# The first block's Down projection as seven block products

## The edit

Down is now computed in a 2 x 2 block form: the weights as A (two halves of the inner dimension x two halves of the outputs) and `hid` as B (two halves of the inner dimension x two halves of the tokens), in seven products of 11 steps with 128x512 operands. Each step is 12 matmuls. Of the four weight combinations, S1 and S2 are made on GpSimd, S3 and S4 on VectorE; VectorE makes the four combinations of `hid`, and adds each product straight into the quarters of `x2T` that it belongs to. Weights come raw in blocks of 128x512, twelve buffers deep; the reload of `hid` is issued from ScalarE's queue. The last four steps of the last product run output by output.

The norm behind Down: `acc` is multiplied with ones at full width, root and reciprocal are taken of 128x1044, and `sd2` is used in place of the spread in PSUM. The second tile of the next block, A0+1, is split in this block already. At the start of gate and up the b21 operand comes earlier, the spread of the norm comes one product later and the wait for its copy in SBUF later still; the second pair's weights are loaded and rounded earlier.

```diff
@@ order of the products
+DOWN = (("A11", "B11"), ("A12", "B21"), ("S3", "T3"), ("S1", "T1"), ("S2", "T2"), ("S4", "B22"), ("A22", "T4"))
+DSTEPS = KH * len(DOWN)
+RAW_OF = {"A11": ("A11",), "A12": ("A12",), "A22": ("A22",), "S3": ("A11", "A21"), "S1": ("A21", "A22"), "S2": ("A11",), "S4": ("A12",)}
+RAW_SLOTS = 12
+STEP_SLOTS = 4
+TWIST = 4
@@ norm_total, k == 2 (VectorE)
+                for n, cols in enumerate((slice(0, BANK), slice(BANK, TP))):
+                    dve.wait_ge(N["sd"], pieces_upto(1) + n + 1)
+                    dve.reciprocal(sd2[:, cols], sd2[:, cols]).then_inc(N["r"], 2)
@@ loads (SyncE)
-                sp.wait_ge(S["keep_st"], 16 + 16 * KD)
-                sp.wait_ge(S["op_lo"], 7 * HALF)
+                sp.wait_ge(S["x_st"], 32)
+                sp.wait_ge(S["op_lo"], 8)
                 load_pair(1)
...
+                for n in range(4, len(RAWS)):
+                    load_down(n)
@@ GpSimd
-                for j, s in ((0, S1), (1, S3)):
-                    pool.wait_ge(S["gs_used"], used(NF - 1, s))
-                    split(pool, DOWN0 + j, j, DOWN0 // 2 + 1, DOWN0 + j - 2)
-                with pool.Fori(UP0 // 2 + 1, TILES // 2) as i:
-                    split_pair(i)
-
-                split(pool, A0, 0, TILES // 2 + 1, A0 - 2)
+                def combine_down(q):
+
+                    name, k = DOWN[q // KH][0], q % KH
+                    if name == "S1":
...
+                        pool.tensor_tensor(weight_source(q), raw_tile(raw_at(q, "A21")), raw_tile(raw_at(q, "A22")), ALU.add).then_inc(S["dw_sum"], 1)
+                    elif name == "S2":
...
+                        pool.tensor_tensor(weight_source(q), weight_source(q), raw_tile(raw_at(q, "A11")), ALU.subtract).then_inc(S["dw_sum"], 1)
+
+                for q in range(DSTEPS):
+                    if q + 1 < DSTEPS:
+                        combine_down(q + 1)
+                    pool.wait_ge(S["dw_hi"], q + 1)
+                    pool.tensor_tensor(d_lo[q % STEP_SLOTS][:, :], weight_source(q), d_hi[q % STEP_SLOTS][:, :], ALU.subtract).then_inc(S["dw_lo"], 1)
+                    if q == DP4 * KH + 5:
+                        pool.wait_ge(S["dw_lo"], DP4 * KH + 1)
+                        split(pool, A0, 0, A0 // 2 + 1, A0 - 2)
+                    if q == DP4 * KH + 8:
+                        split(pool, A0 + 1, 1, A0 // 2 + 1, A0 - 1)
@@ ScalarE
-                act.activation(rs_wide[:, :], wide(6, T1), ACT.Copy).then_inc(S["rs_b"], 1)
+                act.activation(rs_wide[:, :], wide(2, T1), ACT.Copy).then_inc(S["rs_b"], 1)
...
+                    act.activation(d_hi[q % STEP_SLOTS][:, :], weight_source(q), ACT.Copy).then_inc(S["dw_hi"], 1)
...
+                    act.activation(o_hi[q % STEP_SLOTS][:, :], operand_source(q), ACT.Copy).then_inc(S["do_hi"], 1)
...
+                for n, (cols, sums) in enumerate(((slice(0, BANK), bank(5)), (slice(BANK, TP), wide(6, TP - BANK)))):
+                    act.wait_ge(N["ss"], 4 + n)
+                    act.activation(sd2[:, cols], sums, ACT.Sqrt, scale=1.0 / D, bias=eps[:, :]).then_inc(N["sd"], 1)
@@ VectorE
+                def rest_values(q):
+
+                    dve.wait_ge(S["do_hi"], q + 1)
+                    dve.tensor_tensor(o_lo[q % STEP_SLOTS][:, :], operand_source(q), o_hi[q % STEP_SLOTS][:, :], ALU.subtract).then_inc(S["do_lo"], 1)
+
+                def difference(name, k, a, b):
+
+                    dve.tensor_tensor(hid_block(T_HOME[name], k), hid_block(a, k), hid_block(b, k), ALU.subtract).then_inc(S["dn_t"], 1)
...
+                for q in range(2, DSTEPS):
+                    s, k = divmod(q, KH)
+                    rest_values(q)
+                    if q + 1 < DSTEPS:
+                        combine_weights(q + 1)
+                    combine_values(s, k)
+                    p, late = divmod(k - 3, 2)
+                    if s and p >= 0 and not late:
+                        add_product(s - 1, p)
@@ TensorE
                 for s in range(PRODUCTS):
                     if s == S3:
                         norm_sum(pe, 1)
-                    if s == S4:
-                        norm_spread(pe, 1)
+                    if s == A22:
+                        pe.wait_ge(N["r"], 2 * pieces_upto(1))
+                        pe.wait_ge(S["gs_out"], out_of(0, "s"))
+                        spread(sq[0], 1, 2).then_inc(N["ss"], 1)
                     product(0, s)
...
+                    for q, (w, src) in enumerate(((d_hi, o_hi), (d_hi, o_lo), (d_lo, o_hi))):
+                        last = mm(down_bank(s, p), w[j][:, p * P:(p + 1) * P], src[j][:, :], start=(k == 0 and q == 0), stop=(k == KH - 1 and q == 2))
...
+                for q in range(DSTEPS - TWIST):
+                    operands_ready(q)
+                    for p in range(HALF):
+                        last = down_step(q // KH, q % KH, p)
+                    last.then_inc(S["dn_used"], 1)
+                operands_ready(DSTEPS - 1)
+                for p in range(HALF):
+                    for k in range(KH - TWIST, KH):
+                        last = down_step(DP4, k, p)
+                last.then_inc(S["dn_used"], 1)
+                pe.wait_ge(N["acc"], 2 * (KD + 1) + CREDIT)
+                mm(bank(5), ones[:, :], acc[:, 0:BANK], start=True, stop=True).then_inc(N["ss"], 1)
+                mm(bank(6), ones[:, :], acc[:, BANK:T1], start=True, stop=True)
+                mm(bank(7, TP - T1), ones[:, :], acc[:, T1:TP], start=True, stop=True).then_inc(N["ss"], 1)
```

More of the change, by code:

```diff
@@ L44 @@
 UP0 = W_OUT0 + KD
-DOWN0 = UP0
-TILES = DOWN0 + NF
+TILES = UP0
 OUT_ORDER = [c for q in range(HALF) for c in (q, HALF + q)]
@@ L53 @@
 EVICT = "v s c22 w u1 c11 g0 c12 g1 hid1 c21 u0 hid0".split()
-KEPT = 4
+STAY = range(2, 6)
+KH = NF // 2
+DOWN = (("A11", "B11"), ("A12", "B21"), ("S3", "T3"), ("S1", "T1"), ("S2", "T2"), ("S4", "B22"), ("A22", "T4"))
+DSTEPS = KH * len(DOWN)
+RAW_OF = {"A11": ("A11",), "A12": ("A12",), "A22": ("A22",), "S3": ("A11", "A21"), "S1": ("A21", "A22"), "S2": ("A11",), "S4": ("A12",)}
+RAWS = [(s * KH + k, name, k) for s, (w, _) in enumerate(DOWN) for k in range(KH) for name in RAW_OF[w]]
+RAW_SLOTS = 12
+STEP_SLOTS = 4
+TWIST = 4
+DP1, DP2, DP7, DP5, DP6, DP3, DP4 = range(7)
+ADDS = (2, 1, 1, 1, 2, 1, 1)
 HEADS = 8
@@ L474, in build @@
         S.update(first_sems)
+        dw_lds = [nc.alloc_semaphore(name=f"dw_ld{j}") for j in range(RAW_SLOTS)]
         xin_lds = [sem(f"xin_ld{j}") for j in range(NT)]
@@ L719, in product_bank, with down_bank, hid_block, t_done @@
             return bank((PRODUCTS * i + s) % 8)
-        def down_bank(d):
-            return 2 * ((d + 1) % 4)
+        def down_bank(s, p):
+            return bank((2 + HALF * (s % 2) + p) % 8)
+        def hid_block(name, k):
+            return hid[:, k + KH * (int(name[1]) - 1), (int(name[2]) - 1) * BANK:int(name[2]) * BANK]
+        T_HOME = {"T1": "B11", "T2": "B11", "T3": "B12", "T4": "B21"}
+        T_COUNT = {"T1": 0, "T3": KH, "T2": 2 * KH, "T4": 3 * KH}
+        def t_done(name, k):
+            return T_COUNT[name] + k + 1
+        def raw_at(q, name):
+            return RAWS.index((q, name, q % KH))
+        def raw_tile(n):
+            return hid_block("B11", RAWS[n][2]) if RAWS[n][0] >= DP4 * KH else d_raw[n % RAW_SLOTS][:, :]
+        def wait_raw(engine, q, name):
+            n = raw_at(q, name)
+            engine.wait_ge(dw_lds[n % RAW_SLOTS], 16 * (n // RAW_SLOTS + 1))
+        def weight_source(q):
+            name = DOWN[q // KH][0]
+            if name in ("S1", "S2", "S4"):
+                return hid_block("B12", q % KH)
+            return raw_tile(raw_at(q, RAW_OF[name][0]))
+        def operand_source(q):
+            name = DOWN[q // KH][1]
+            return hid_block(T_HOME.get(name, name), q % KH)
+        def added(s, p=HALF - 1):
+            return HALF * sum(ADDS[:s]) + ADDS[s] * (p + 1)
+        def stored_before(i):
+            return len([f for f in range(i % 2, i, 2) if f not in STAY])
         def mix_gain(c):
@@ L838, in load_pair, with load_down @@
                     sp.dma_start(gu_raw[i % 2][:, :, :, :], A["gate_up"][i]).then_inc(S[f"gu_ld{i % 2}"], 16)
-                def load_hid(first, last):
-                    for f in range(first, last):
-                        sp.dma_start(hid[:, f, :], hid_keep[:, f, :]).then_inc(S["hid_ld"], 16)
+                def load_down(n):
+                    q, name, k = RAWS[n]
+                    if n >= RAW_SLOTS:
+                        sp.wait_ge(S["dw_lo"], RAWS[n - RAW_SLOTS][0] + 1)
+                    elif n >= 4:
+                        sp.wait_ge(S["gs_used"], used(NF - 1, (A11, S2, S1, S3)[n // 2 - 2]))
+                    if q >= DP4 * KH:
+                        sp.wait_ge(S["dn_t"], t_done("T4", k))
+                        sp.wait_ge(S["do_lo"], DP6 * KH + k + 1)
```

(195 more changed lines are left out.)

91 lines of the change are left out of this document (64 added, 27 removed).

## What the kernel has to compute

```python
x = x + mix @ w_out[l]
h = rms_norm(x, g_ffn[l])
x = x + (jax.nn.silu(h @ w_gate[l]) * (h @ w_up[l])) @ w_down[l]   # w_down: 2816 x 1024
# second block: x gets meta tokens (1040 in all), then
u = rms_norm_2(h, g_mix[layer])
z = jnp.einsum('bld,df->blf', u, w_in[layer])
```

## The kernel as it stood

| | |
|---|---|
| median of 3 runs | 3392.05 us (3387.78 to 3392.68) |
| profiled execution, its own time | 3388.14 us |
| its span in the profile | 3386.3 us |
| TensorE matmul (PE) busy | 3217.8 us, 95% |
| VectorE (DVE) busy | 1649.5 us, 49% |
| ScalarE (ACT) busy | 1126.6 us, 33% |
| GpSimd (POOL) busy | 992.5 us, 29% |
| mean granted TensorE clock | 0.975 of full speed |

### One profiled run, no edit

How to read it: one execution, slowest core, us unless ns; L and a number is a source line. 1 busy time by engine, 2 the same in 40 slices (tenths; PEclk the granted TensorE clock), 3 DMA queues, 4 the chain that set the end, 5 groups by cost and what they waited for, 6 DMA issues and landing times.

```text
span 3386.3 us, 51779 instructions
## 1 busy us (share of the span) xinstructions
PE 3217.8 (95%) x20325; PEld 2841.0 (84%) x20325; DVE 1649.5 (49%) x2795; ACT 1126.6 (33%) x2100; POOL 992.5 (29%) x672
## 2 busy tenths in 40 slices
PE   7999989899999998999999899999999999789997
PEld 5677767688887887999999799998999999679997
DVE  4555556655554545666666723255455044522223
ACT  3433333333322213555555621155455111300002
POOL 3112223787772323222222133200000222012222
PEclk9999999999999998999999999999999999889998
DMA  4011112122234112000000012100000121468988
GB/s 155 26 32 32 32 63 87 63 87 75 81 107 173 45 45 93 20 20 26 20 20 20 14 44 82 65 25 26 23 23 20 69 95 62 175 216 308 318 307 292
DMA packets 80577, 294.90 MB, mean 87 GB/s; under 512 B 11298, under 2 KB 16226, under 8 KB 77200
## 3 DMA queue, kind: packets, MB, share of 16 engines
q1 hardware_dynamic: 69744, 251.92, 21.2%
q0 software_dynamic: 6160, 18.63, 2.2%
q10 hardware_dynamic: 4496, 21.90, 1.6%
HBM read 239.39 MB, written 47.70 MB: 85 GB/s over the span
## 4 chain that ended last, share of the span: by engine, by line
PE 55%; DVE 3%; issue 2%; ACT 1%; DMA 0%; POOL 0%; POOLq 0%; SPq 0%; DVEq 0%; ACTq 0%
PE PS L630 14%; PE PS L3003 7%; PE PS L3425 7%; PE PS L618 5%; PE PS L3188 4%; PE PS L3455 3%; PE PS L3067 3%; PE PS L3034 3%; PE PS L3264 3%; PE PS L3229 2%; PE PS L3068 0%; PE PS L3016 0%; PE PS L3201 0%; DVE where L2855 0%; PE PS L3265 0%
## 5 line engine op out<-in xcount | busy, mean ns | idle before, releaser
L652 POOL CAST w_hi<-ring 128x1024 fp32r<-128x1024 f32 x130 | 137.9, 1061 | 1547.8 <-PE PS L630 436.0
L654 POOL TENSOR_TENSOR w_lo<-ring,w_hi 128x1024 fp32r<-128x1024 f32 x130 | 333.2, 2563 | 10.5
L2142 ACT ACTIVATE EA<-EA,small_sb 128x1040 f32<-128x1040 f32 x144 | 166.8, 1158 | 192.5 <-DVE small_sb L2545 192.2
L2545 DVE CUSTOM_DVE_ANT_0 EA<-PS,biasH,low_a 128x1024 f32<-128x1024 f32 x128 | 163.5, 1278 | 56.4 <-PE PS L3034 56.4
L3003 PE MATMUL PS<-u_hi,w_hi 128*128 128x348 f32 x504 | 173.5, 344 | 0.0
L3003 PE MATMUL PS<-u_lo,w_hi 128*128 128x348 f32 x504 | 162.1, 322 | 0.0
L3003 PE MATMUL PS<-u_hi,w_lo 128*128 128x348 f32 x504 | 161.9, 321 | 0.0
L1563 DVE TENSOR_TENSOR hid_lo<-hid,hid_hi 128x1024 fp32r<-128x1024 f32 x44 | 95.0, 2200 | 121.7 <-ACT hid_hi L1213 121.7
L1647 PE MATMUL PS<-u_hi,w_hi 128*128 128x512 f32 x352 | 147.2, 418 | 3.0 <-POOL w_lo L654 2.3
L630 PE MATMUL PS<-u_hi,w_hi 128*128 128x348 f32 (+1 forms) x552 | 131.2, 342 | 13.1 <-POOL w_lo L654 7.4
L3067 PE MATMUL PS<-Va,PTa 128*128 128x128 f32 (+1 forms) x1152 | 139.9, 275 | 0.0
(11 more groups left out here) (479 smaller groups left out, 8260.2 us busy)
## 6 DMA issues: line engine op xcount, KB each, us to landing
ring<-in_stream SPq DMA_DIRECT2D x130, 512.0 KB, 3.5
w_gate_sb<-in_w_gate SPq DMA_DIRECT2D x64, 512.0 KB, 6.6
w_up_sb<-in_w_up SPq DMA_DIRECT2D x64, 512.0 KB, 7.0
w_down_sb<-in_w_down SPq DMA_DIRECT2D x64, 512.0 KB, 5.7
gu_raw<-in_gate_up SPq DMA_DIRECT2D x22, 1024.0 KB, 5.6
hid_keep<-hid_out SPq DMA_DIRECT2D x17, 512.0 KB, 2.9
hid<-hid_keep SPq DMA_DIRECT2D x17, 512.0 KB, 10.4
x_keep<-xT ACTq DMA_DIRECT2D x1, 4176.0 KB, 13.0
```

The source lines that it names most:

```text
L652: pool.tensor_copy(w_hi[j][:, :, :], w_raw[j][:, :, :]).then_inc(S["w_rounded"], 1)
L654: pool.tensor_tensor(w_lo[j][:, :, :], w_raw[j][:, :, :], w_hi[j][:, :, :], ALU.subtract).then_inc(S["w_split"], 1)
L2142: act.activation(e[0:m, :], e[0:m, :], ACT.Exp, scale=-1.0, bias=small[0:m, 8 + 2 * par + k:9 + 2 * par + k], accum_out=small[0:m, 12 + 2 ...
L2545: dve.tensor_tensor_reduce(e[0:m, 0:T1], wide(2 * k, T1, m), bias, -1.0, low_a[0:m, t, k:k + 1], ALU.add, ALU.min, low).then_inc(S["aa_max ...
```

## Timing with the edit

The edit cost 0.58% of the run time.

The changed kernel takes 3410.27 us (median of 4 runs, 3408.54 to 3411.32) against 3389.91 us for the kernel before in the same session: a ratio of 1.0058, 95% interval 1.0044 to 1.0072. It is 20 us slower. The profiled execution's span is 3406.7 us, against 3386.3 us.

A forecast was written before the change was run, and what follows sets the result against it. TensorE was taken to bound Down: 34 us off for fewer matmuls, 9 given back to preparation, 8 and 4 off elsewhere, 37 in sum, taken as 35. Forecast 3357 us, range 3340 to 3376 us.

The forecast's parts named there:

- the two stretches outside it: Outside Down: 8 us off at the start of gate and up, 4 us off before the next block; 12 saved elsewhere.
- TensorE's own work: In Down: TensorE bounds the stage; 924 matmuls instead of 1,056, 209 to 215 us, 31 to 37 us removed.
- That in five of the seven products the preparation fits into the 2.7 us of a step, and so costs nothing: In Down: one GpSimd subtraction and two VectorE operations out of SBUF a step fit into TensorE's 2.7 us step.
- GpSimd and VectorE take turns in S1 and S2: In Down: 3.5 us a step, 0.8 over TensorE's; 22 steps lose 17 us, prepared steps hide 8, 9 given back.
- Start of gate and up, 8 us off: Diagonals' wait (4.9 us) moves behind two more products; slot_lo wait (4.2 of 5.2 us) shrinks by earlier preparation: 8 us off.
- A0+1 split early, 4 us off: Before the next block: splitting A0+1 early takes away most of a 5.0 us wait, 4 us off.
- the norm's tail: Behind Down: saves nothing; two matmuls and two hand-overs go, two wide reciprocals of 3.3 us per 128x512 come.
- The forecast's case for a slower kernel: In Down: VectorE paces 77 steps at 3.5 us; Down 270 us, 24 more, kernel 3404 us; chance of slower 0.08.

## Review

### Why the prediction was wrong

Forecast was a gain of 35 us; measured was a loss of 20 us. The main cause is that in Down TensorE, with 132 fewer matmuls, lost 58 us against its own pace, because its operands were not prepared in time. With three changes of order alone (VectorE waits for the reload of x2T at its first use, it combines weights two steps ahead, and GpSimd splits the next block's tiles last) the kernel took 3375.35 us instead of 3410.27, a ratio of 0.9955 to the kernel before, and Down 233.5 us instead of 267.2.

The forecast's terms add up to 37 us off, which it took as 35. Of the 57 us between that sum and the result, 46 lie in Down (25 us off forecast, 21 us on measured) and 11 in the two stretches outside it, which were to give 12 us.

- **TensorE's own work: right.** The forecast counted 924 matmuls at 0.226 us. That held: a product that is not held up takes 29.9 us, 2.72 us a step.
- **That in five of the seven products the preparation fits into the 2.7 us of a step, and so costs nothing: this step failed.** Each engine's busy time was added up and found below 2.7 us, and the order in which each waits for the other was not followed. The start and the end of Down had no term either. Three costs came in by this:
  - VectorE's queue holds a wait for the reload of x2T ahead of step 2, although x2T is first used at step 14. The reload stands behind 15 tiles of hid, with the DMA engines full at 411 GB/s; VectorE stood for 16.1 us and TensorE for 19.4 us. With the wait moved to the first use the kernel took 3396.21 us, 14 us less, and Down became 15.5 us shorter. What is left there is the reload of hid itself (ScalarE waits 7.9 us for it, TensorE 4.2 us).
  - For S3 and S4 VectorE combines the weights just one step ahead, behind the rest of the current step, while ScalarE rounds the weights before the values. That closes a ring over the two engines, with GpSimd's subtraction in its way, of 3.26 us a step. With the combination two steps ahead both products ran at 29.9 us, 4.6 and 5.4 us less, and the kernel took 3392.81 us, 17 us less; S1 fell by 4.8 us and the last product by 2.6 us with it, and S2 rose by 1.6 us.
  - GpSimd's splits of the next two tiles sit between the last steps, and the last four steps run output by output, so that none of them starts before the very last rest is made: TensorE waited 7.8 us. With the splits behind the last step the kernel took 3402.3 us, 8 us less.
- **GpSimd and VectorE take turns in S1 and S2: the mechanism was right, the size was 9 us against 14.** Forecast were 3.5 us a step and 9 us lost in all, with three prepared steps hiding the rest. Measured were 3.41 us a step and 14.0 us lost (37.5 + 36.3 - 2 x 29.9); with the ring out of the way 10.8 us (32.7 + 37.9 - 2 x 29.9). With GpSimd's combinations left out, S1 and S2 took 31.2 and 29.9 us. The Trainium skill, "SBUF — State Buffer", section "Who interferes with whom", says that a VectorE instruction with two SBUF inputs contends with a GpSimd instruction that reads SBUF, and that one with at most one SBUF input, outside the 2-port perf modes, does not. This trace agrees: in S1 and S2 VectorE's 0.68 us operations with two inputs from SBUF took up to 1.78 us beside GpSimd's, and its 1.21 us additions out of PSUM never more than 1.21 us.
- **Start of gate and up, 8 us off: missed.** From its first matmul to Down's first it took 443.9 us against 444.5 us. The wait for the diagonals fell from 4.9 to 0.5 us and that for slot_lo from 5.2 to 0.5 us, but 8.8 us for t_lo came instead. GpSimd now prepares the second pair at that time, and VectorE's steps toward t4 (a combination of the inputs for gate and up) took 1.64 to 1.75 us where they took 0.68 to 0.75. The rows are the same step of VectorE in the changed kernel and in the one before. GpSimd was at work from 602.2 to 612.0 us in the changed kernel and stood idle from 597.5 to 614.3 us in the one before. This rests on the two traces alone; no run isolated it.

```profile
604.20 1.64 DVE L1658 TENSOR_TENSOR t_raw<-t_raw,t_lo 128x512 f32<-128x512 f32 x1
603.88 0.69 DVE L1545 TENSOR_TENSOR t_raw<-t_raw,t_lo 128x512 f32<-128x512 f32 x1
```

- **A0+1 split early, 4 us off: the wait went, the time did not.** The 5.0 us wait for w_lo became one of 1.5 us on TensorE's own queue, but TensorE's way through A0 up to that wait took 21.3 us where it took 14.9, and from A0 to the next block's loop it is 52.9 us against 52.8. Scaling x by factors in SBUF made VectorE take turns with GpSimd's rests there (up to 3.46 us an operation, against 1.30 us out of PSUM). With the norm made as before on top of the three changes of order, the kernel took 3368.38 us, 7.0 us less, and the stretch from A0 to A0+1 16.3 us where it was 22.7; from A0 to the loop it then took 46.5 us, so that the early split is worth 6.3 us once nothing takes it back. The forecast priced the norm's tail (right: 17.2 us against 17.7, the two wide reciprocals taking 6.7 us) and left out what reads its result.
- **The forecast's case for a slower kernel** had VectorE pace all 77 steps at 3.5 us, with 270 us in Down and 3404 us in all. Down's 267 us and the kernel's 3410 us are near that, but mostly by luck: the second product ran at 2.72 us a step, only S1's and S2's steps went by that mechanism, and about 31 of the 58 us lost (23.4 in the first product, 7.9 by the splits between the last steps) sit where nobody was busy at the limit or GpSimd worked on other things.

What is left over TensorE's pace in the kernel with the three changes is 24 us: 9.0 in the first product, 10.8 in S1 and S2, and 4.6 in the last product, where TensorE waits 2.6 us for the last rest and restarts at half the clock. No run isolated the first and the last of these.

### What to carry to other kernels

A budget of busy times per step shows only that preparation can keep up; whether it does is settled by walking each engine's queue in order and asking, at every wait, what sits behind it that the bottleneck needs sooner. A wait belongs at the first use, work for a later stage behind the last work of this one, and a combination that feeds another engine which feeds back belongs far enough ahead; here two steps were enough and one was not. Before an operand is moved from PSUM to SBUF, or work is moved to GpSimd, look at who else reads two SBUF operands at that time.

### What the runs showed of the hardware

- The turns cost both engines: beside VectorE, GpSimd's 1.29 us operations on 128x512 took 1.73 to 1.77 us each, through S1 and S2, and VectorE's 0.68 us ones 1.66 to 1.78 us, except right behind an addition out of PSUM (0.68 us). A step with two of each took 3.41 us, close to 2 x 1.74. Strictly one behind the other they would need 2 x (0.68 + 1.29) = 3.94 us by their durations alone, so the turns overlap in part.
- Short waits did not lower TensorE's clock in Down. From 1060 to 1260 us, with up to 3.41 us a step and a gap in nearly every step (0.2 to 0.5 us, once 1.3), the granted clock stayed at full speed (2.4 GHz). It was lower only around and behind the two long waits: 0.70 in the stretch with the one of 19.4 us and 0.82 in the 12 us behind it, 0.77 in the stretch with the one of 7.8 us and 0.94 in the 9 us behind that; these figures mix the two levels (2.4 and 1.2 GHz). Windows view of the changed kernel:

```profile
1140.00:1160.00 20.00, 17.40 (x71) 12.67 (x70) 19.79 (x16) 6.92 (x12) 20.00 (x13) 1.00 0.48 157
1160.00:1180.00 20.00, 17.49 (x72) 12.65 (x70) 19.86 (x14) 6.93 (x12) 20.00 (x13) 1.00 0.48 145
...
1260.00:1280.00 20.00, 12.24 (x45) 9.61 (x44) 13.63 (x9) 5.80 (x9) 14.82 (x8) 0.77 0.00 0
```

- A reciprocal of 128x512 on VectorE took 3.35 us, five times a subtraction of that size. With two wide ones (6.7 us) the norm's tail took 17.2 us, where it took 17.7 us with the matmuls and hand-overs that they replaced.
